# Turning the scanned state back on VectorE instead of GpSimd

## The edit

`scan_out` goes from GpSimd; its four instructions and its waits stand behind the two scans in VectorE's `scan_in`. GpSimd keeps the DMA and the copy, and its loop has only these two. The wait for `h_ready` ahead of L1161 asks for the state of the tile before.

```diff
-            def scan_out(i, t):
-                ...
-                pool.wait_ge(gs_ready, i * TPB + (t + 1))
-                pool.wait_ge(h_ready, i * TPB + t + GO)
-                nc.gpsimd.tensor_tensor(o1, gs[t % 2][:, :, :], cb, ALU.mult)
-                link(nc.gpsimd.tensor_tensor(o2, gs[t % 2][:, :, :], sb_, ALU.mult))
-                ...
-            def scan_block(i, last=False):
-                scan_out(i, 0)
-                ...
-                if not last:
-                    pool.wait_ge(bu_ready, i * TPB + TPB)
-                    scan_b(i + 1)
-                    pool.wait_ge(h_used, i * TPB + TPB + GO)
-                    scan_c(i + 1)
+            def scan_block(i):
+                pool.wait_ge(bu_ready, i * TPB + TPB)
+                scan_b(i + 1)
+                pool.wait_ge(h_used, i * TPB + TPB + GO)
+                scan_c(i + 1)
...
             with pool.Fori(0, SB - 1) as i:
-                link.loop(i, 4)
                 scan_block(i)
-            link.done(SB - 1)
-            scan_block(SB - 1, True)
...
-                dve.wait_ge(h_ready, i * TPB + max(t - 1, 0) + GO)
+                dve.wait_ge(h_ready, i * TPB + t + GO)
                 ...
                 V.tensor_tensor_scan(g[:, 1, :], r, g[:, 1, :], 0.0, ALU.mult, ALU.add).then_inc(gs_ready, 1)
+                dve.wait_ge(gs_ready, i * TPB + (t + 1))
+                V.tensor_tensor(o1, g[:, :, :], cb, ALU.mult)
+                link(V.tensor_tensor(o2, g[:, :, :], sb_, ALU.mult))
+                if t == 0:
+                    dve.wait_ge(h_used, i * TPB + GO)
+                h = hs[t // 2]
+                V.tensor_tensor(h[:, t % 2, 0, :], o1[:, 0, :], o2[:, 1, :], ALU.subtract)
+                V.tensor_tensor(h[:, t % 2, 1, :], o1[:, 1, :], o2[:, 0, :], ALU.add).then_inc(h_ready, 1)
 
-            CONV_LINKS = 15
+            CONV_LINKS = 19
```

More of the change, by code:

```diff
@@ L413, in scan_c @@
                 nc.gpsimd.tensor_copy(cstage[:, :, :, :].rearrange("p a b c -> p (a b c)"), src).then_inc(c_staged, 1)
-            def scan_out(i, t):
-                cb = cosi[:, t, :].unsqueeze(1).to_broadcast([P, 2, L])
-                sb_ = sini[:, t, :].unsqueeze(1).to_broadcast([P, 2, L])
-                pool.wait_ge(gs_ready, i * TPB + (t + 1))
-                pool.wait_ge(h_ready, i * TPB + t + GO)
-                nc.gpsimd.tensor_tensor(o1, gs[t % 2][:, :, :], cb, ALU.mult)
-                link(nc.gpsimd.tensor_tensor(o2, gs[t % 2][:, :, :], sb_, ALU.mult))
[L424 to L428, removed]
-            def scan_block(i, last=False):
-                scan_out(i, 0)
-                scan_out(i, 1)
-                if not last:
[L434 to L437, removed]
-                    pool.wait_ge(bu_ready, i * TPB + TPB)
-                    scan_b(i + 1)
-                    pool.wait_ge(h_used, i * TPB + TPB + GO)
-                    scan_c(i + 1)
+            def scan_block(i):
[3 more added lines that the diff above has]
+                scan_c(i + 1)
             def c_part(part, a, b):
```

## The program it belongs to

```python
lam_bar = jnp.exp(lam * dt)                       # complex, 64 groups x 64 states
b_bar = ((lam_bar - 1.0) / lam)[..., None] * b
bu = jnp.einsum('gpc,blgc->blgp', b_bar, ug.astype(jnp.complex64))
def combine(e1, e2):
    a1, h1 = e1
    a2, h2 = e2
    return a1 * a2, a2 * h1 + h2
_, h = lax.associative_scan(combine, (a, bu), axis=1)
y = jnp.einsum('gcp,blgp->blgc', c, h).real + d_skip.astype(f32) * ug
```

## Where the time went without the edit

| | |
|---|---|
| median of three runs | 2173.88 us |
| the profiled execution, whole | 2174.53 us |
| its span, first to last instruction | 2172.9 us |
| TensorE busy | 2127.8 us (98%) |
| VectorE busy | 1543.2 us (71%) |
| ScalarE busy | 1033.6 us (48%) |
| GpSimd busy | 267.0 us (12%) |
| mean granted TensorE clock | 0.998 |

### Its profile

One profiled execution on the slowest core, in us unless ns is written; L12 is line 12 of the kernel. 1 busy time (PEld: TensorE's weight loads), 2 busy tenths in 40 slices (PEclk: granted clock), 3 DMA queues, 4 the chain that ended last, 5 costly groups with the idle time before them and its releaser, 6 DMA issues.

```text
span 2172.9 us, 51647 instructions
## 1 busy us (share of the span) xinstructions
PE 2127.8 (98%) x20608; PEld 2075.7 (96%) x20608; DVE 1543.2 (71%) x2015; ACT 1033.6 (48%) x1342; POOL 267.0 (12%) x178
## 2 busy tenths in 40 slices
PE   7999999999999999999999999999999999999997
PEld 7999999999999999999999889899999999999997
DVE  7889999999745677768867767776666666654554
ACT  6544444444454445556444454654444444444443
POOL 0354444445200000000001000000000000000000
PEclk9999999999999999999999999999999999999999
DMA  7555555555656556655655311355555655556654
GB/s 265 184 169 182 178 184 190 182 182 181 202 192 192 190 201 203 197 176 166 210 181 189 105 61 52 108 176 193 193 192 193 193 194 192 194 180 199 192 190 138
DMA packets 107106, 387.84 MB, mean 178 GB/s; under 512 B 12032, under 2 KB 12160, under 8 KB 106752
## 3 DMA queue, kind: packets, MB, share of 16 engines
q1 hardware_dynamic: 104400, 375.44, 52.9%
q0 software_dynamic: 2176, 9.78, 1.3%
q10 hardware_dynamic: 432, 1.21, 0.1%
HBM read 384.29 MB, written 2.10 MB: 178 GB/s over the span
## 4 chain that ended last, share of the span: by engine, by line
PE 79%; DVE 14%; issue 4%; ACT 2%; DMA 0%; DVEq 0%; SPq 0%; ACTq 0%
PE ps_main L1714 24%; PE ps_main L1715 23%; PE ps_main L1716 23%; DVE w_lo L996 6%; ACT w_hi L506 1%; DVE m L1155 1%; DVE m L1156 1%; PE ps_aux L2069 1%; DVE acc L1162 1%; PE ps_main L2040 1%; PE ps_main L2041 1%; PE ps_main L2042 1%; PE ps_main L1956 1%; DVE g_scan L1165 0%; DMA w_raw<-wmain 0%
## 5 line engine op out<-in xcount | busy, mean ns | idle before, releaser
L996 DVE TENSOR_TENSOR w_lo<-w_raw,w_hi 128x1024 fp32r<-128x1024 f32 x718 | 916.6, 1293 | 419.5 <-ACT w_hi L506 411.7
L506 ACT ACTIVATE w_hi<-w_raw 128x1024 fp32r<-128x1024 f32 x718 | 748.4, 1048 | 711.7 <-PE ps_main L1716 656.6
L1714 PE MATMUL ps_main<-xs,w_hi 128*128 128x256 f32 x1664 | 463.2, 278 | 7.6 <-DVE w_lo L996 6.6
L1715 PE MATMUL ps_main<-xs,w_hi 128*128 128x256 f32 x1664 | 460.2, 277 | 0.0
L1716 PE MATMUL ps_main<-xs,w_lo 128*128 128x256 f32 x1664 | 460.2, 277 | 0.0
L1714 PE MATMUL ps_main<-x3s,w_hi 128*128 128x256 f32 x1408 | 389.3, 276 | 0.0
L1715 PE MATMUL ps_main<-x3s,w_hi 128*128 128x256 f32 x1408 | 388.8, 276 | 0.0
L1716 PE MATMUL ps_main<-x3s,w_lo 128*128 128x256 f32 x1408 | 388.8, 276 | 0.0
L1714 PEld LDWEIGHTS ps_main<-xs,w_hi 128*128 128x128 f32 x1664 | 312.9, 188 | 16.0 <-DVE w_lo L996 11.6
L1716 PEld LDWEIGHTS ps_main<-xs,w_lo 128*128 128x128 f32 x1664 | 312.4, 188 | 0.0
L1715 PEld LDWEIGHTS ps_main<-xs,w_hi 128*128 128x128 f32 x1664 | 312.4, 188 | 0.0
(11 more groups left out here) (428 smaller groups left out, 3724.4 us busy)
## 6 DMA issues: line engine op xcount, KB each, us to landing
w_raw<-wmain SPq DMA_DIRECT2D x622, 512.0 KB, 3.6
w_raw<-wdown SPq DMA_DIRECT2D x80, 512.0 KB, 3.7
w_raw<-wdown SPq DMA_DIRECT2D x16, 256.0 KB, 2.7
bias<-bias POOLq DMA_DIRECT2D x8, 384.0 KB, 3.4
x_res<-xt POOLq DMA_DIRECT2D x4, 512.0 KB, 7.0
out<-x_res SPq DMA_DIRECT2D x3, 512.0 KB, 2.8
x_first<-xt SPq DMA_DIRECT2D x2, 512.0 KB, 6.9
x_first<-xt ACTq DMA_DIRECT2D x2, 512.0 KB, 9.5
```

Of the source, the lines that this page charges most:

```text
L506: nc.scalar.activation(whi[:, s, 0:width], raw[:, s, 0:width], ACT.Copy).then_inc(hi_ready, 1)
L996: V.tensor_tensor(wlo[:, s, 0:width], raw[:, s, 0:width], whi[:, s, 0:width].bitcast(F32), ALU.subtract)\
L1714: nc.tensor.matmul(out, whi[:, s, w], high[:, k, :], start=(first and kk == 0), stop=False)
L1715: nc.tensor.matmul(out, whi[:, s, w], low[:, k, :], start=False, stop=False)
```

## Forecast, written ahead of the run

The prediction took the path from anchor through VectorE to unit 15, then TensorE, as the bound: 8.56 us added less 5.96 removed per block, 20.8 us over eight, from 2173.9 to 2194.7 us, range 2184 to 2203.

## Measured

Change in run time: +0.96%.

The changed kernel takes 2197.14 us, the median of four runs (2195.20 to 2199.63), against 2174.31 us of the kernel before in the same comparison. The ratio is 1.0096, with a 95% interval of 1.0080 to 1.0113: slower by 22.8 us. The forecast was 2194.7 us, from 2184 to 2203. The profiled execution took 2199.63 us, 2197.7 of them in its span.

What follows compares the result with a forecast made beforehand.

Steps and rivals of the forecast that it cites:

- The bound: Scan stage: a block is VectorE's work from anchor to `w_lo` of unit 15, then TensorE's round to unit 0; 58.04 us.
- anchor: Point in each block where `w_hi` of unit 4 waits until TensorE has used unit 0; VectorE can't run ahead of it.
- unit 15: First split of position 6; TensorE waits for its `w_lo`, where VectorE's part of the block's path ends.
- balance rival: Whole block: VectorE's total work counts, 8.56 us come and 8.61 go, so 2173.5 us, not slower; chance 0.11.
- What is removed: VectorE ahead of unit 15: instructions slowed while GpSimd works get faster, 5.96 us per block; 2.65 us more off the path.
- What is added: VectorE ahead of unit 15: four turns back of 2.14 us, 8.56 us per block; bounds 1.90 to 2.36 us per turn.
- What is moved: GpSimd's DMA of the next matrices comes earlier, its copy waits for `scan_y` as before; claimed to cost nothing.
- The sum: Up to unit 15 VectorE gets 8.56 - 5.96 = 2.60 us more per block, 20.8 us for eight blocks.
- unit 13: Its `w_lo` comes behind three turns; part of the delay may show there, only taking from the wait at unit 15.
- my list of the splits behind the new waits: Splits queued on VectorE behind the new waits: units 5, 6, 13 and 15, for which TensorE waits.
- The clock: Rival: TensorE's longer waits lower its granted clock, 1.7 us per block, 13.6 us on top, 2208.3 us; chance 0.06.
- the tail: VectorE's work behind unit 15: 2.65 us less to do and 2.27 us idle before, so no new wait there.

Runs made afterwards that it cites:

- the second: Changed kernel with the turns of t = 2 and 3 moved behind unit 15, VectorE's work unchanged: 2176.64 us, ratio 1.0007 to the kernel before.
- third experiment: Kernel with the turns of t = 2 and 3 already moved, now t = 0 and 1 also moved, behind positions 2 and 3: 2168.14 us, ratio 0.9967 to the kernel before.

## Afterwards

### Why the prediction was right, and where it wasn't

- *The bound.* The chain from the anchor through VectorE to unit 15 was the right path. The four kernels that move, leave out or add turns follow it: 39.95, 35.67, 37.80 and 42.07 us with four, two, three and five turns ahead of unit 15, 2.1 us per turn, and VectorE's total work doesn't matter. The balance rival is refuted by the second and third experiment.
- *What is removed.* Predicted 5.96 us ahead of unit 15. The path grew by 2.51 us with four turns of 2.13, so 8.52 - 2.51 = 6.01 us went. That they went because GpSimd fell silent is shown by the kernel that lets it speak again, and by the 6.03 us between the kernel before and the one without turns.
- *What is added.* 2.14 us predicted per turn, 2.13 measured, with 0.69, 0.69, 0.42, 0.42 us and waits of 0.03 us. The choice of 0.04 over 0.15 for a wait, by fixed address, held. The rule of the Trainium skill ("VectorE: DVE Perf Modes", The DRAIN you can't avoid), by which the semaphores in a chain cost nothing, would have made it 1.90 us; the trace disagrees by 0.23 us per turn with two waits.
- *What is moved.* GpSimd's DMA and copy cost nothing, as said: no wait for either shows in TensorE's waits.
- *The sum.* 20.8 us predicted for the path, 19.7 measured in the profiles; the first block cost a little more, the last 1.96 us, as its relief was larger. The forecast lies 2.4 us under the measured median, and a part of that closeness is luck, since the path came out 1.1 us smaller than forecast and the clock, which had no place in the sum, came on top.
- *Where the waits show.* Wrong place: I named unit 13, and it is unit 7, which my list of the splits behind the new waits leaves out. I had reckoned the added time at unit 13 alone and hadn't asked, split by split, how early each `w_lo` came. For this kernel it made no difference, since a wait at unit 7 is taken off the one at unit 15; for the version that I expected to be at 2167 us it made 9.
- *How large the waits are.* I expected TensorE's waits for `w_lo` to come to about 27 us; they come to 21.1. The stage grew by 22.6 us, of which 14.5 are idle time and 8.1 busy time (468.3 against 460.2 us): the matmuls at the lower clock, those that start 0.118 us apart, and 0.16 us per wait that the profile counts as busy. I had also read the nine waits as one per block and a second one in the first; they are three in the first block and one in each of the next six, and in the eighth the matmul of unit 15 comes only 0.3 us late.
- *The clock.* I gave it as a rival with a chance of 0.06 and 13.6 us. It does happen, in two blocks of eight, for 3.2 us. It should have been a term of the sum with bounds of nothing and 13 us, not an either-or. In the profiled execution path and clock give the stage's growth; that the clock is also what the 22.8 us of the medians have over the path's 19.7 is likely, but not shown.
- The idle time that VectorE has ahead of the anchor grew from 0.36 to 1.32 us at unit 4 alone, so the tail had room, as said.

### What to carry to other kernels

In a pipeline with a ring, look for the last instant at which an engine may start (the anchor) and for each deadline behind it, and add up what stands between; total busy time, which fell here while the kernel got slower, didn't decide. Work that nobody needs soon goes behind the deadline, and here which engine does it came second: the same four turns on the same engine cost 23 us ahead of the deadlines, and behind them the kernel is 6 us under the one before. Check every deadline, not only the one that waits now, since a cured wait uncovers the next.

### What the runs showed of the hardware

- A VectorE instruction with both inputs in SBUF that starts while a GpSimd instruction runs gets longer until that one ends and then takes about its own time or part of it (0.69 to 1.78 us, 0.42 to 1.40 us); a product from PSUM keeps its 0.68 us. In the kernel before one ran beside GpSimd:

```profile
238.08 0.68 DVE L1155 TENSOR_TENSOR m<-ps_aux,cos_t 128x512 f32<-128x512 f32 x1
...
237.04 2.28 POOL L422 TENSOR_TENSOR turns<-g_scan,sin_t 128x512 f32<-128x512 f32 x1
```

This agrees with what the Trainium skill says of the shared port ("SBUF — State Buffer", Who interferes with whom). What I hadn't expected is how much placement matters: 1.5 us lost per tile on the path in the kernel before, 3.1 us in the kernel with both engines busy at once.
- TensorE idle for 0.5 us in dense work never lowered the granted clock in this stage. Beside an idle time of 1.9 to 2.1 us it was lowered in some blocks, for 3.4 us (1.6 us lost behind unit 15, nothing ahead of it). Beside one of 4.0 to 4.2 us it was lowered in all five blocks that had one, for 6.8 us each (2.4 us lost). So a microsecond on the path can cost nearly two.
- On VectorE a wait for its own last result costs 0.11 us against running on (the next instruction starts 0.03 us after the end in place of 0.08 before it). Where that instruction takes an address from the loop's register it starts 0.15 us after the end. In the eighth block of the kernel before, which is written out and has fixed addresses, the same lines start 0.03 us after it (536.10 + 0.95 against 537.08):

```profile
536.10 0.95 DVE L1191 TENSOR_SCALAR tmp<-conv_cgv,par 128x256 f32<-128x256 f32 x1
537.08 0.91 DVE L1192 SCALAR_TENSOR_TENSOR sq<-conv_cgv,par,tmp 128x256 f32<-128x256 f32 x1
```
